# Gate and up weights handled as two halves, and the tails of stick-breaking attention in hi/lo form, in a two-block transformer kernel

**Profiler page.** The page is one execution under the profiler, slowest core; times in us unless marked ns, Lnnn a source line. Parts: engine busy times, 40 slices in busy tenths (PEclk is TensorE's granted clock), DMA queues, the critical chain, the costliest instruction groups (busy, mean ns, idle before and its releaser), DMA issues.

```text
span 1687.3 us, 34367 instructions
## 1 busy us (share of the span) xinstructions
PE 1668.0 (99%) x13457; PEld 1631.9 (97%) x13457; DVE 944.0 (56%) x1188; ACT 839.7 (50%) x1167; POOL 737.7 (44%) x488
## 2 busy tenths in 40 slices
PE   8999999999999999999999999999999999999999
PEld 7999999999999999999999899999999989899999
DVE  6785556534655556555466755455555557565543
ACT  7344454455544544443476644444445347654442
POOL 5135544354555445543332355533554525145520
PEclk9999999999999999999999999999999999999999
DMA  8568877543877756676642466766667732256673
GB/s 236 155 174 233 230 189 206 151 134 89 229 219 201 205 142 177 173 198 173 176 119 82 125 175 174 201 173 173 176 174 190 181 92 73 78 155 194 177 212 110
DMA packets 538690, 283.57 MB, mean 168 GB/s; under 512 B 12345, under 2 KB 532912, under 8 KB 538608
## 3 DMA queue, kind: packets, MB, share of 16 engines
q1 hardware_dynamic: 537696, 281.06, 60.9%
q0 software_dynamic: 848, 1.33, 0.4%
q10 hardware_dynamic: 64, 0.02, 0.0%
HBM read 281.29 MB, written 5.53 MB: 170 GB/s over the span
## 4 chain that ended last, share of the span: by engine, by line
PE 83%; DVE 5%; ACT 5%; DMA 3%; issue 2%; POOL 1%; SPq 0%; ACTq 0%; POOLq 0%; DVEq 0%
PE bank L1711 25%; PE bank L1713 24%; PE bank L1712 24%; DVE w_lo L1190 3%; ACT w_hi L754 2%; PE bank L2129 2%; PE bank L1755 1%; DMA raw<-in_ffn_wi 1%; DMA raw<-in_w_down 1%; DVE xg_lo L1201 1%; DMA raw<-in_w_up 1%; PE bank L2164 1%; POOL up L632 1%; PE bank L2092 1%; PE bank L1962 0%
## 5 line engine op out<-in xcount | busy, mean ns | idle before, releaser
L1711 PE MATMUL bank<-xg_hi,w_hi 128*128 128x256 f32 (+1 forms) x2504 | 719.1, 287 | 2.9 <-DVE w_lo L1190 2.9
L1713 PE MATMUL bank<-xg_hi,w_lo 128*128 128x256 f32 (+1 forms) x2504 | 714.0, 285 | 0.0
L1712 PE MATMUL bank<-xg_lo,w_hi 128*128 128x256 f32 (+1 forms) x2504 | 713.4, 285 | 0.0
L1190 DVE TENSOR_TENSOR w_lo<-raw,w_hi 128x2048 fp32r<-128x2048 f32 (+3 forms) x199 | 496.2, 2493 | 270.6 <-ACT w_hi L754 270.4
L754 ACT ACTIVATE w_hi<-raw 128x2048 fp32r<-128x2048 f32 (+3 forms) x212 | 442.0, 2085 | 264.8 <-PE bank L1713 252.2
L1711 PEld LDWEIGHTS bank<-xg_hi,w_hi 128*128 128x128 f32 x2504 | 472.3, 189 | 5.8 <-issue 4.2
L1713 PEld LDWEIGHTS bank<-xg_hi,w_lo 128*128 128x128 f32 x2504 | 472.5, 189 | 0.0
L1712 PEld LDWEIGHTS bank<-xg_lo,w_hi 128*128 128x128 f32 x2504 | 470.9, 188 | 0.7
L632 POOL TENSOR_TENSOR up<-gate,up 128x256 f32<-128x256 f32 (+1 forms) x132 | 304.3, 2305 | 252.9 <-ACT gate L1113 252.8
L1711 PE MATMUL bank<-act_hi,w_hi 128*128 128x256 f32 (+1 forms) x1056 | 301.0, 285 | 0.6 <-DVE w_lo L1190 0.4
L1712 PE MATMUL bank<-act_lo,w_hi 128*128 128x256 f32 (+1 forms) x1056 | 300.3, 284 | 0.0
(11 more groups left out here) (338 smaller groups left out, 1928.8 us busy)
## 6 DMA issues: line engine op xcount, KB each, us to landing
raw<-in_ffn_wi SPq DMA_DIRECT2D x176, 512.0 KB, 5.0
raw<-in_ffn_wo SPq DMA_DIRECT2D x32, 1408.0 KB, 7.1
raw<-in_w_gate SPq DMA_DIRECT2D x44, 512.0 KB, 4.0
raw<-in_w_up SPq DMA_DIRECT2D x44, 512.0 KB, 5.2
raw<-in_w_down SPq DMA_DIRECT2D x16, 1408.0 KB, 7.1
raw<-in_a_w_in SPq DMA_DIRECT2D x24, 512.0 KB, 5.4
raw<-in_a_in SPq DMA_DIRECT2D x20, 512.0 KB, 5.8
raw<-in_w_o SPq DMA_DIRECT2D x16, 512.0 KB, 4.7
```

Source lines behind the costliest of these rows:

```text
L1190: v.tensor_tensor(w_lo[slot][:, 0:n], raw[slot][:, 0:n], w_hi[slot][:, 0:n].bitcast(F32), ALU.subtract).then_inc(rest_ready, 1)
L1711: mm(to, lhsT=w_hi[slot][:, w], rhs=hi[:, k, cols], start=start and i == 0, stop=False)
L1712: mm(to, lhsT=w_hi[slot][:, w], rhs=lo[:, k, cols], start=False, stop=False)
L1713: ins = mm(to, lhsT=w_lo[slot][:, w], rhs=hi[:, k, cols], start=False, stop=stop and i == len(order) - 1)
```

**Old kernel.**

| what | value |
|---|---|
| median of three runs | 1688.99 us |
| the profiled execution: its own time, its span | 1689.13 us, 1687.3 us |
| TensorE busy | 1668.0 us (99%), 13457 matmuls |
| VectorE, ScalarE, GpSimd busy | 944.0 us (56%), 839.7 us (50%), 737.7 us (44%) |
| granted TensorE clock | 1.00 |
| DMA | 283.57 MB, mean 168 GB/s |
| chain that ended last, by engine | PE 83%, DVE 5%, ACT 5%, DMA 3%, issue 2%, POOL 1% |

**Task.**

```python
def swiglu(h, w_gate, w_up, w_down):
    return (jax.nn.silu(h @ w_gate) * (h @ w_up)) @ w_down

def stick_breaking_attention(q, k, v):            # per block of 128 queries
    ...
        z = jnp.einsum("bhtd,bhsd->bhts", qb, kb) * scale
        log_not = jnp.where(causal, jax.nn.log_sigmoid(-z), 0.0)
        tail = lax.cumsum(log_not, axis=3, reverse=True) - log_not
        log_a = jax.nn.log_sigmoid(z) + tail
        a = jnp.where(causal, jnp.exp(log_a), 0.0)
        outs.append(jnp.einsum("bhts,bhsd->bhtd", a, vb))

def first_block(...):
    for i in range(DEPTH):
        ...
        x = x + jnp.concatenate([y_main, y_mem], axis=-1) @ w_o[i]
        x = x + swiglu(rmsnorm(x, ffn_norm[i]), w_gate[i], w_up[i], w_down[i])
```

**Change tried.** Gate and up become halves with semaphores of their own (`gate_landed`, `gate_head`, `gate_rest`, `gate_used`). The load of a gate half waits for the last low split of gate in its slot, the load of the up half for that of up; ScalarE and VectorE split the halves one by one; TensorE waits for gate before the first product and for up before the second. In the loops, VectorE takes the gate half before it drains the banks and the up half after. The transfers that go beside the first two feed-forwards' weights start four chunks later. The tails' operand is kept as a high and a low part, so the tails become short-form products. The order at the end of the stick-breaking mixer changes, one scaling of queries and keys in the differential attention moves up, and the second down chunk's low-weight products follow all its high-weight products.

```diff
-             ("up0", FT, 2, 2 * KT * P), ("down0", KT, 1, F),
+             ("up0", FT, 1, 2 * KT * P), ("down0", KT, 1, F),
...
@@ sync, feed_forward
-                for first, last, also in ((0, 8, beside), (8, FT // 2, None)):
-                    with sp.Fori(first, last) as i:
-                        for s in range(2):
-                            load(f.ups, 2 * i + s, s, pick(gate, 2 * i + s), pick(up, 2 * i + s))
-                        if also:
-                            also(i)
+                def gate_and_up(c, s):
+                    slot = (f.ups.first + s) % 2
+                    if isinstance(c, int) and c < 2:
+                        free(f.ups, c)
+                    else:
+                        sp.wait_ge(gate_rest, f.acts + c - 1)
+                    sp.dma_start(part(slot, 0), pick(gate, c)).then_inc(gate_landed[slot], 16)
+                    free(f.ups, c)
+                    sp.dma_start(part(slot, 1), pick(up, c)).then_inc(landed[slot], 16)
+                for c in range(4):
+                    gate_and_up(c, c % 2)
+                with sp.Fori(2, 10) as i:
+                    for s in range(2):
+                        gate_and_up(2 * i + s, s)
+                    if beside:
+                        beside(i - 2)
+                for c in (FT - 2, FT - 1):
+                    gate_and_up(c, c % 2)
@@ scalar
+            def split_gate_and_up(ups, pair, s, g, slot):
+                act.wait_ge(gate_landed[slot], 16 * (ups.acts // 2 + pair + 1))
+                if isinstance(pair, int) and pair == 0:
+                    act.wait_ge(weights_used, g - 1)
+                else:
+                    act.wait_ge(gate_used, ups.acts + 2 * pair + s - 1)
+                act.activation(w_hi[slot][:, GATE], raw[slot][:, GATE], ACT.Copy).then_inc(gate_head, 1)
+                act.wait_ge(landed[slot], landed_at(ups, pair, s))
+                act.wait_ge(weights_used, g - 1)
+                act.activation(w_hi[slot][:, UP], raw[slot][:, UP], ACT.Copy).then_inc(head_ready, 1)
@@ vector
+            def split_gate(ups, pair, s):
+                slot = (ups.first + s) % 2
+                v.wait_ge(gate_head, ups.acts + 2 * pair + s + 1)
+                v.tensor_tensor(w_lo[slot][:, GATE], raw[slot][:, GATE], w_hi[slot][:, GATE].bitcast(F32), ALU.subtract).then_inc(gate_rest, 1)
+            def split_up(ups, pair, s):
+                slot = (ups.first + s) % 2
+                v.wait_ge(head_ready, ups.first + 2 * pair + s + 1)
+                v.tensor_tensor(w_lo[slot][:, UP], raw[slot][:, UP], w_hi[slot][:, UP].bitcast(F32), ALU.subtract).then_inc(rest_ready, 1)
...
-                v.scalar_tensor_tensor(out=spl[:, :, :], in0=zm[:, :, :], scalar=0.0, in1=soft_tail,
-                                       op0=ALU.max, op1=ALU.add).then_inc(s_soft, 1)
+                v.scalar_tensor_tensor(out=spl_hi[:, :, :], in0=zm[:, :, :], scalar=0.0, in1=soft_tail,
+                                       op0=ALU.max, op1=ALU.add).then_inc(s_soft_hi, 1)
+                settle(v.scalar_tensor_tensor(out=soft_tail, in0=zm[:, :, :], scalar=0.0, in1=soft_tail, op0=ALU.max, op1=ALU.add))
+                v.tensor_tensor(spl_lo[:, :, :], soft_tail, spl_hi[:, :, :].bitcast(F32), ALU.subtract).then_inc(s_soft_lo, 1)
... diff_mixer
-                    if 0 <= h < 8:
+                    if 0 <= h < 7:
+                        scale_queries_and_keys(h)
...
+                    if i == 7:
+                        scale_queries_and_keys(7)
                     take_part(2)
... out_projection
-                    elif i < 3:
-                        split_ahead(stage.first + i)
+                    elif i == 1:
+                        split_ahead(stage.first + 1)
+                    else:
+                        (split_gate, split_up)[i - 2](ffns[FEEDS[n]].ups, 0, 0)
                     for d in ((), range(4), (4, 5), (6, 7))[i]:
                         prepare(e, d, d % 2, x[:, d, c])
... feed_forward, in the loop
-                        up(2 * i + s, s, False, lambda: split(ups, i + 1, s))
+                        up(2 * i + s, s, False, lambda: split_up(ups, i + 1, s), lambda: split_gate(ups, i + 1, s))
@@ tensor, tails
-                    pe.wait_ge(s_soft, j + 1)
+                    pe.wait_ge(tri_ready, 1)
                     pe.wait_ge(v_ready, attends("stick", j) + 1)
-                    for e in range(2):
-                        mm(bank[:, 6 + e, 0:SEQ], lhsT=tri[:, :], rhs=spl[:, e, 0:SEQ], start=True, stop=False)
-                        mm(bank[:, 6 + e, P:SEQ], lhsT=ones[:, :], rhs=spl[:, e, SEQ:384], start=False, stop=True)
-                        ins = mm(bank[:, 6 + e, SEQ:384], lhsT=tri[:, :], rhs=spl[:, e, SEQ:384], start=True, stop=True)
+                    for spl, there in ((spl_hi, s_soft_hi), (spl_lo, s_soft_lo)):
+                        pe.wait_ge(there, j + 1)
+                        for e in range(2):
+                            mm(bank[:, 6 + e, 0:384], lhsT=tri_r[:, :], rhs=spl[:, e, :], start=spl is spl_hi, stop=False)
+                        for e in range(2):
+                            ins = mm(bank[:, 6 + e, P:SEQ], lhsT=ones_r[:, :], rhs=spl[:, e, SEQ:384], start=False, stop=spl is spl_lo)
                     ins.then_inc(s_tails, 1)
... last unit of the stick mixer
+                    if layer and u == 2 + MT:
+                        scores, turn_values, tails, outputs = steps
+                        scores()
+                        early(layer, 0)
+                        turn_values()
+                        early(layer, 1)
+                        early(layer, 2, range(4))
+                        tails()
+                        early(layer, 2, range(4, EARLY))
+                        early(layer, 3, range(3))
+                        outputs()
+                        early(layer, 3, range(3, EARLY))
+                        break
... feed_forward, up
+                            heads = first and q != c and 0 in tiles
+                            if q and 0 in tiles:
+                                if heads:
+                                    pe.wait_ge(head_ready, ups.first + c + 1)
+                                else:
+                                    lows_ready()
+                            ins = heads_first(*at, lows_ready if q else gate_lows, **flags) if heads else product(*at, **flags)
+                            if q == 0 and KT - 1 in tiles:
+                                ins.then_inc(gate_used, 1)
...
                 down(0, 0, halves_there)
-                pe.wait_ge(rest_ready, downs.first + 2)
-                down(1, 1, acts_there)
+                pe.wait_ge(head_ready, downs.first + 2)
+                pe.wait_ge(drained, downs.first)
+                heads_first(bank[:, 5, 0:n], (downs.first + 1) % 2, 0, (f.hi, f.lo), f.act_cols, range(FT), acts_there,
+                            lambda: pe.wait_ge(rest_ready, downs.first + 2)).then_inc(weights_used, 1)
```

More of the change, by code:

```diff
@@ L94, in plan @@
     names = [("mem0", 2, 3, triple), ("conv", MT, 3, triple), ("wo0", 4, 2, 2 * KT * P),
-             ("up0", FT, 2, 2 * KT * P), ("down0", KT, 1, F),
+             ("up0", FT, 1, 2 * KT * P), ("down0", KT, 1, F),
              ("mem1", 2, 3, triple), ("stick", MT, 3, triple), ("wo1", 4, 2, 2 * KT * P),
-             ("up1", FT, 2, 2 * KT * P), ("down1", KT, 1, F),
-             ("up2", FT, 2, 2 * KT * P), ("down2", KT, 1, F),
+             ("up1", FT, 1, 2 * KT * P), ("down1", KT, 1, F),
+             ("up2", FT, 1, 2 * KT * P), ("down2", KT, 1, F),
              ("diff", 8, 3, triple), ("wo2", 4, 2, 2 * KT * P),
-             ("up3", FT, 2, 2 * KT * P), ("down3", KT, 1, F),
-             ("up4", FT, 2, 2 * KT * P), ("down4", KT, 1, F),
+             ("up3", FT, 1, 2 * KT * P), ("down3", KT, 1, F),
+             ("up4", FT, 1, 2 * KT * P), ("down4", KT, 1, F),
              ("win", 2, 4, triple), ("uqi", 1, 1, 1024), ("uq", 8, 1, 1024), ("wo3", 4, 2, 2 * KT * P),
-             ("up5", FT, 2, 2 * KT * P), ("down5", KT, 1, F)]
+             ("up5", FT, 1, 2 * KT * P), ("down5", KT, 1, F)]
     stages = {n: Stage(n, c, d, s) for n, c, d, s in names}
@@ L154, in two_blocks @@
                 nm1, sm1, rs1 = (sb(n, [P, 4], F32, ph) for n in ("nm1", "sm1", "rs1"))
-                zm, sl, spl = (sb(n, [P, 2, 384], F32, ph) for n in ("zm", "sl", "spl"))
+                zm, sl = (sb(n, [P, 2, 384], F32, ph) for n in ("zm", "sl"))
+                spl_hi, spl_lo = (sb(n, [P, 2, 384], F32R, ph) for n in ("spl_hi", "spl_lo"))
+                tri_r, ones_r = (sb(n, [P, P], F32R, ph) for n in ("tri_r", "ones_r"))
                 causal = sb("causal", [P, 384], F32, ph)
@@ L214, in two_blocks @@
         half_head, half_rest = sem("half_head"), sem("half_rest")
+        gate_landed = [sem(f"gate_landed{s}") for s in range(2)]
+        gate_head, gate_rest, gate_used = sem("gate_head"), sem("gate_rest"), sem("gate_used")
```

(50 more changed lines are left out.)

**Forecast.** TensorE, busy 99% of the span, was taken to bound the kernel. Waits 5 us plus tails 3 us, less 0.5 us for added semaphore waits, gave 7.5 us saved, hence 1681.5 us, range 1677 to 1687.

**Outcome.** Change in run time: -0.46%.

The changed kernel takes 1681.12 us (median of six runs, 1680.14 to 1683.65) against 1689.93 us of the kernel before in the same session; the ratio is 0.9954, with a 95% interval from 0.9944 to 0.9964. That is 7.8 us less by the ratio and 8.8 us by the medians; the profiled executions differ by 8.7 us. The profiled execution took 1680.4 us, with a span of 1678.5 us, against 1689.13 and 1687.3 us.

The account below looks back on a forecast made before the run.

Parts of the forecast that it names:

- Halves buy nothing in the steady loop: Steady gate/up loop: TensorE shows no wait on weights there, so loading, splitting and signalling in halves acts only at stage ends.
- waits on low weights: Five TensorE waits, 3.9 us; about 2.5 us in reach, mostly at the first feed-forward's third chunk; one in the first mixer.
- The waits on `xg_lo`: Feed-forward entries: VectorE splitting by halves brings the last normalised tiles about 2 us earlier, removing nearly all of 2.2 us.
- Two changes of order: The 0.6 us wait before the attention logits and the 0.5 us wait ahead of the last tails should go.
- The short tails: Short-form tails take 0.95 to 1.6 us instead of 1.8, saving 0.2 to 0.85 us in six units, 3 us taken.
- The small wait for the low part: Tails: the low part is ready near 346.7, as the high products end; a small wait may eat part of the saving.
- A wait inside each chunk: Each of 132 chunks gains a TensorE semaphore wait; 0.5 us counted in all, 13 us if it stops weight preloading.
- the way to a slower kernel: The wait inside each chunk stops weight preloading, costing 0.1 us each, 13 us in all, about 1694 us; slower given 0.06.

**Why the prediction was right, and which of its terms were not.**

The main cause of the 8.8 us is the handling of gate and up in halves. With it alone taken back, and the tails, orders and late low weights left as changed, the kernel took 1687.7 us against 1681.1 us, 6.6 us of the gain (5.9 us by the ratios to the kernel before in the same session). Two effects make it up. When gate and up were loaded and split in halves, but TensorE waited for both before its first product, the kernel took 1684.9 us. So 3.8 us come from TensorE starting on gate while up is still split, and the other 2.8 us from loads and splits that start earlier.

The forecast of 1681.5 us (range 1677 to 1687) hit the total, in part by luck: its terms were off in both directions and cancelled. It put 5 us on waits, 3 us on the tails and took 0.5 us off. Its own entries for the waits add up to 5.8 us (2.5, 2.2, 0.6 and 0.5); no reason is given for the 0.8 us that it left off.

- Halves buy nothing in the steady loop and act at stage ends: right. The gate/up stretch of the fifth feed-forward, which has no projection ahead of it, took 133.73 us before and 133.62 us after, and 133.62 us with whole chunks put back too.
- Of the 3.9 us of waits on low weights one is in the first mixers and 2.5 us are in reach, most of them at the third chunk of the first feed-forward: this step failed in its places. None of the five is in the first mixers; the largest, 1.4 us, is in the last feed-forward, and all 3.9 us went. Both large ones are at the fourth chunk, with 1.3 us in the first feed-forward and 1.4 us in the last. That chunk is loaded only when the second chunk is split, and that, in turn, stood behind the normalised tiles. In the last one the wait also hung on one transfer that took 7.0 us; with the whole chunks put back it did not return there. The later row copies were not the whole cause: with whole chunks and late copies, the first feed-forward still waited 0.8 us at its fourth chunk. Whether the other 0.5 us are theirs is not shown. The other three waits are 0.2 us in the third feed-forward, 0.4 us at a down chunk and 0.5 us in a projection. When the low weights were awaited first again, as before, the one in the projection came back in full and the down stretch grew by 0.3 us, so these two belong for the most part to the late low weights and not to the halves.
- The waits on `xg_lo`, the low part of the normalised operand, would go, 2.2 us: right for the second and the sixth feed-forward. At the fourth they went (1.2 and 0.56 us lost before, from start to start), and another took their place: TensorE waited 1.6 us for GpSimd's sum of squares, so that its gate/up stretch took 135.60 us against 135.57. The term was read as a sum over the span, without asking at each entry which wait ends next. All the same the halves are worth more here than the waits of before show: with whole chunks in the changed kernel this stretch took 137.95 us, with 2.0 us on `xg_lo` and a stretch at half clock behind it.
- Two changes of order would bring 0.5 and 0.6 us: this step failed. The order at the end of the stick-breaking mixer asked for a third product of the output projection whose low weights GpSimd had ready only at 404.1 us, and TensorE stood still for 2.5 us. With the order of before put back the kernel took 1679.0 us, 2.1 us less than with the change (1.7 us less in the stretch of the trace, the rest being clock). The forecast looked at the wait that the new order removes, and not at what the product that moved ahead itself needs. In the differential attention, a wait of 0.6 us on `aqkv` (queries, keys and values of a head) became one of 0.8 us on `apt` (its transposed probabilities).
- The short tails would save 3 us: about right, with 2.2 to 2.4 us where no long wait lies behind them. A unit takes 12.00 us instead of 12.46. The tails of a unit take 1.31 us instead of 1.75, in the middle of the 0.95 to 1.6 us that were forecast. A 128-column product behind one of its kind cost 0.06 us, in proportion, which was the good end of the bound, but the first product of the high part took 0.05 us more than in proportion, the first of the low part 0.11 us and the last of the tails 0.05 us. The small wait for the low part that was forecast is there, about 0.15 us.
- A wait inside each chunk would cost 0.5 us in all, or 13 us at worst: it costs nothing that shows. The fifth feed-forward has 22 such waits and became 0.11 us shorter. So the way to a slower kernel that the prediction named does not exist here; the real danger was in the order.
- Not forecast: products with high weights first at the second down chunk. 0.3 us in each of three feed-forwards are their work, as they returned when the low weights were awaited first again (1682.5 us).

Short tails and new order together are worth nothing: with both put back the kernel took 1681.2 us. What is left of the gain is that of the halves, 6.6 us, and of the late low weights, 1.0 us by the trace and 1.4 us by the medians; about 1 us of the 8.8 us is tied to no single part.

The clock has a part in the differences between kernels. With whole chunks put back, all ten runs had a mean granted clock below 1.000, while half of the changed kernel's six runs had 1.000. Runs of the two kernels with the same mean clock lie about 4 to 5 us apart, an estimate from few runs. So the 6.6 us are what the halves are worth in this kernel, falls of the clock included, and not a sum of waits alone.

**What to carry to other kernels.**

An engine that bounds a kernel at 99% can still lose its last percent where a stage begins. What it waits for there is a chain of load, split and normalisation, and the order of the work on another engine sets when that chain ends. Cut the chunk where one engine queues two jobs, and check the chunks behind the first as well, since a slot is freed by an earlier chunk's split. When work is moved forward to fill a wait, look up when each operand of the moved work is ready: here it cost 2.1 us to fill a wait of 0.5 us. A wait of 2 us on TensorE can cost nearly twice that, by the clock that follows it.

**What the runs showed of the hardware.**

**The granted clock after a wait.** Four times, in three traces, the granted clock went from 1.00 to 0.5 for about 3.5 us soon after waits of TensorE. The waits were 2.5 us in the kernel with the long tails, 2.1 us at the start of the kernel with whole chunks, 2.0 us and then 0.4 us at its fourth feed-forward, and 0.4 us and then 1.3 us where TensorE waited for both halves. At that fourth feed-forward, for example, the clock was 0.51 from 957.7 to 961.2 us, and 1.00 before and behind. It is the lower of the two levels (1.2 GHz instead of 2.4). The spacing of products with 272 columns went from 0.125 to 0.227 us, so such a stretch costs about 1.5 us, an estimate from these spacings. With the long tails the mixer's stretch was 1.7 us longer than their own products explain (4.5 us against 2.8 us). It doesn't follow each time. The changed kernel kept 1.00 behind its 2.5 us in the profiled execution, and its six runs divide by their mean granted clock: 1680.1, 1680.4 and 1680.5 us at 1.000, 1681.7 and 1682.4 us at 0.999, 1683.7 us at 0.998. With the long tails six of seven runs were below 1.000; with the long wait taken out, one of four. The Trainium skill, "TensorE: Matmul & The Clock Gate", Part 1, says that the throttled state is the default and that activity releases it; the trace agrees as far as the release goes, with the clock back at 1.00 after TensorE had worked without a wait.

**GpSimd beside VectorE.** GpSimd's product of gate and up, which nobody touched, became shorter. Its instructions before and after, as the view of the tile has them (min/median/max ns):

```profile
L632 POOL TENSOR_TENSOR up<-gate,up x132: 732/2464/2550, 127.5 to 1620.4; 128x256 f32<-128x256 f32 x66, 128x272 f32<-128x272 f32 x66
```

```profile
L654 POOL TENSOR_TENSOR up<-gate,up x132: 732/1412/2084, 126.8 to 1611.9; 128x256 f32<-128x256 f32 x66, 128x272 f32<-128x272 f32 x66
```

The shortest is 732 ns in both; the median lost 1.05 us, as VectorE's split went from 2.29 us to two of 1.22 us. Where VectorE splits four halves almost without a gap, two additions of GpSimd took 5.93 us, though one takes 0.79 us by itself a few us earlier. That is what TensorE waited for at the fourth feed-forward, seen in GpSimd's and in TensorE's timeline of the changed kernel:

```profile
947.60 0.79 POOL L595 TENSOR_TENSOR ssq<-ssq,sq 128x272 f32<-128x272 f32 x1
...
955.54 5.93 POOL L595 TENSOR_TENSOR ssq<-ssq,sq 128x272 f32<-128x272 f32 x2 [3.46 <-DVE sq L1652]
```

```profile
961.53 0.73 PE L1810 MATMUL bank<-ssq,ones 128*128 128x272 f32 x2 [1.63 <-POOL ssq L595]
```

The Trainium skill, "SBUF — State Buffer", section "SBUF: two separate sides", describes one port pair that VectorE, with two operands in that memory, and GpSimd hold in turns, each for its whole instruction. The trace agrees: before the change, a product that started at 1509.14 us, during a split of 2.29 us that ended at 1511.0 us, took 2.46 us and ended at 1511.6 us, and one at 1504.11 us, beside no split, took 0.74 us. That the sums would have ended in time without the splits was not tried.

**A short product in the short float type.** From its start to the next of the same form, a 128-column product took 0.060 us and a 384-column one 0.175 us, both in proportion to the 0.118 us of 256 columns. The first 384-column product of the high part took 0.226 us and that of the low part 0.281 us.
